# A Mamba-2 scan whose decay difference and mask are accumulated in PSUM, with heads in column pairs

## The chip, the cores and the metric

The kernel runs on one core of one Trainium2 chip, in float32 with matmuls in fp32 and fp32r. The metric is the device time of an execution in microseconds, the median of several runs. A profiled execution of its own gives the engines' timelines.

## The reference

Four layers over 256 tokens of width 1024: layers 0 and 3 are Mamba-2 (SSD) mixers, layer 1 is sliding-window attention, layer 2 chunk attention; a mixture of 16 experts with top-2 routing follows each. The change touches the SSD mixer:

```
z, xbc, dt_raw = split(x @ w_in)                 # 2048 | 2048 + 2*4*128 | 32
xs, bs, cs = split(silu(conv4(xbc) + conv_b))
dt = softplus(dt_raw + dt_bias);  a = -exp(a_log);  xdt = xs * dt
acs = cumsum(dt * a)                             # per head (32 heads, 4 groups)
# per chunk of 64 in the reference, with the state h carried between chunks:
seg = acs[l] - acs[s];  decay = exp(where(s <= l, seg, -inf))
y   = einsum(C B^T per group, decay, xdt) + C h exp(acs)  + xs * d_skip
y   = y * silu(z);  y = y * rsqrt(mean(y*y per group) + eps) * norm_w
out = y @ w_out
```

The kernel does not chunk: over all 256 tokens it forms M = exp(acs[l] - acs[s]) * (C B^T), masked to s <= l, and y = M^T xdt. That is the same sum.

## The kernel before

Each engine has its own instruction stream, written out by hand, with semaphores between them; an engine executes its stream in order. T = 256 tokens lie in the free dimension, 128 source tokens s in the partitions. The lower triangle of M for one head has SC = 384 columns: 256 for the first block of 128 sources, 128 for the second.

An SSD layer goes like this. `project_in` makes 20 units of 256 channels (12 of xbc, then 8 of z), each of 48 fp32r matmuls of 128x256 (L407). ScalarE splits each weight tile into a high part (L784), VectorE makes the low part (L1032); ScalarE evacuates each unit, z with silu (L840). VectorE does the convolution beside it. After unit 3, TensorE makes the cumulative sums: three matmuls (L450 to L452) give `acs` by source token as a column for each head, two more give it by target token as a row. The rows go to `acT` in high and low parts (64 partitions), the columns to `dts[:, 7]`. After unit 11, TensorE makes C B^T for the four groups; VectorE masks it with `triu` into `cbm` (L1155, L1156). After unit 19 the 32 transposes of xs (L477) run, four to a bank, eight banks' worth; VectorE multiplies each bank by dt into `xdt` (L1161).

Then the scan over 32 heads, with three buffers (`HB = 3`) of each tile:

- TensorE `bc(h)` (L487): one fp32r matmul with the one-hot column `pick` as weights writes acs[l] of head h into all partitions of bank h % 3. It waits for `seg_sb` of head h - 3.
- VectorE (L1193, L1195): subtracts acs[s] and takes the minimum with 0, in two pieces, into `seg`.
- ScalarE (L846): exp into `dec`.
- GpSimd (L1420): `dec` times `cbm` into `mm_`.
- TensorE `yh(h)` (L500, L501): two fp32 matmuls with 64 columns of `xdt` as weights (256 and 128 moving columns). Even heads write partitions 0 to 63 of their bank, odd heads 64 to 127.
- For every four heads VectorE `gating` (L1169, L1171, two tiles of two instructions each) adds the skip term and multiplies by silu(z), placed behind the subtraction of head 4k + 1. ScalarE squares (L871) behind exp of head 4k + 2. TensorE `sumsq` (L511: four fp32 matmuls, 8 records) follows heads 12, 20 and 28; VectorE `mean_square` (L1175) takes it up.

Each fp32 matmul shows as two records in the trace, an fp32r matmul as one.

After the last head VectorE does gating 14 and 15, the reciprocal of group 0's root (`group_root`, L1180, after ScalarE's L864), the products of tiles 0 to 3 (`group_norm`, L1184) and the low parts (L1037). `project_out` (L423) begins when all 16 gated tiles are done, since its output takes the banks of y, and when the first low part is there.

GpSimd issues the loads of the layer norm's gains behind its part of the scan; SyncE's queue brings all weights.

## Time and profile before

| | before |
|---|---|
| runs, median (lowest to highest) | 1529.13 us (1528.3 to 1532.02), three runs |
| profiled execution, time | 1527.99 us |
| its span | 1526.2 us |
| mean granted TensorE clock | 0.869 of full |
| TensorE busy | 1334.3 us, 87% of the span |
| VectorE, ScalarE, GpSimd busy | 668.8, 507.7, 82.4 us |

The granted clock is the share of TensorE's full speed (2.4 GHz) that the chip grants; the records know two levels, 1.00 and 0.50. Busy is the time with an instruction of the program at work; a matmul's end is modelled, so starts tell more than durations. The mark `[x <-E line]` behind a row is the idle time of the engine before it and what ended it, "issue" where nothing in the profile did. In the shapes, `64*128` is weights of 64 rows and 128 columns. `arena` is the memory that holds `dec`, `mm_`, `cbm`, `xdt` and others; `ps` is PSUM.

### The profile page before, as it was taken

The page shows a single profiled execution, that of the slowest core. Times are in us where ns is not written, and L with a number is a line of the kernel's source. Part 1 is how long each engine was busy: PE and PEld are TensorE (multiplying, and loading weights), DVE is VectorE, ACT ScalarE, POOL GpSimd, SP SyncE. Part 2 cuts the span into 40 slices and gives each one's busy share as a digit, 9 for nine tenths or more (in the row PEclk, how much of TensorE's full clock was granted, in tenths as well). Part 3 has the DMA queues.
Part 4 walks back from the last instruction along what each step waited for, and adds up shares of the span by engine and source line. Part 5 has one row for each costly group of instructions (what it writes and reads, how often), then busy time and mean ns, then how long its engine had stood idle before and what let it go on. Part 6 is the DMA issues. An engine that isn't in the chain of part 4 may idle for free.

```text
span 1526.2 us, 18231 instructions
## 1 busy us (share of the span) xinstructions
PE 1334.3 (87%) x7008; PEld 920.3 (60%) x7008; DVE 668.8 (44%) x1385; ACT 507.7 (33%) x910; POOL 82.4 (5%) x110
## 2 busy tenths in 40 slices
PE   6999879699968886999598887999799989879995
PEld 6998457544457454544497455544499955655542
DVE  3985657511154436111441435211479556663113
ACT  3554334222134332211242332221355433432221
POOL 1000520000010000000000000000000025000000
PEclk8999789699978567999799567899899978978998
DMA  7445003689922017699462118499435420074991
GB/s 290 167 169 191 1 1 123 263 332 424 401 83 84 0 33 298 269 418 424 101 211 94 38 50 324 191 413 425 174 129 184 167 83 1 30 301 169 409 426 70
DMA packets 48328, 303.75 MB, mean 199 GB/s; under 512 B 6850, under 2 KB 10114, under 8 KB 13170
## 3 DMA queue, kind: packets, MB, share of 16 engines
q1 hardware_dynamic: 44848, 291.00, 48.4%
q0 software_dynamic: 3104, 11.14, 2.7%
q8 instruction: 56, 0.92, 0.2%
q10 hardware_dynamic: 290, 0.44, 0.1%
q14 instruction: 30, 0.25, 0.0%
HBM read 299.94 MB, written 2.62 MB: 198 GB/s over the span
## 4 chain that ended last, share of the span: by engine, by line
PE 73%; DVE 11%; issue 9%; ACT 4%; POOL 2%; DMA 1%; DVEq 0%; POOLq 0%; ACTq 0%
PE ps L407 15%; PE ps L656 14%; PE ps L423 8%; PE ps L683 8%; PE ps L639 5%; PE ps L693 4%; PE ps L549 2%; PE ps L585 2%; PE ps L605 2%; PE ps L500 2%; PE ps L568 2%; POOL arena L1420 1%; PE ps L567 1%; DVE x L1077 1%; DVE tile_lo L1032 1%
## 5 line engine op out<-in xcount | busy, mean ns | idle before, releaser
L407 PE MATMUL ps<-xt_parts,tile_hi 128*128 128x256 f32 x1696 | 311.4, 285 | 17.5 <-DVE tile_lo L1032 17.2
L407 PEld LDWEIGHTS ps<-xt_parts,tile_hi 128*128 128x128 f32 x1696 | 267.6, 193 | 19.9 <-issue 14.8
L1032 DVE TENSOR_TENSOR tile_lo<-ring,tile_hi 128x1024 fp32r<-128x1024 f32 x154 | 188.2, 1224 | 166.4 <-ACT tile_hi L784 164.9
L784 ACT ACTIVATE tile_hi<-ring 128x1024 fp32r<-128x1024 f32 x154 | 163.0, 1063 | 236.1 <-PE ps L407 162.5
L407 PE MATMUL ps<-xt_parts,tile_lo 128*128 128x256 f32 x848 | 240.6, 284 | 0.0
L656 PE MATMUL ps<-ring,xg 128*64 128x512 f32 x1024 | 225.4, 592 | 0.0
L407 PEld LDWEIGHTS ps<-xt_parts,tile_lo 128*128 128x128 f32 x848 | 163.3, 193 | 0.0
L656 PEld LDWEIGHTS ps<-ring,xg 128*64 128x64 f32 x1024 | 73.4, 137 | 143.8 <-issue 143.7
L423 PE MATMUL ps<-tile_hi,lhs_parts 128*128 128x512 f32 x384 | 128.8, 413 | 16.7 <-issue 11.3
L1370 DVE TENSOR_TENSOR y_lo<-ps,y_hi 128x512 fp32r<-128x512 f32 x64 | 44.3, 692 | 202.8 <-ACT y_hi L980 202.8
L683 PE MATMUL ps<-ring,hT 128*64 128x512 f32 x512 | 116.9, 598 | 3.8 <-ACT hT L975 3.8
L1360 DVE SCALAR_TENSOR_TENSOR hbuf<-sil,gate_slot,ps 128x256 f32<-128x256 f32 x32 | 15.4, 481 | 195.4 <-ACT sil L968 195.4
L423 PEld LDWEIGHTS ps<-tile_hi,lhs_parts 128*128 128x128 f32 x384 | 75.6, 197 | 41.5 <-issue 20.9
L393 PE MATMUL ps<-ident,x 128*128 128x128 f32 x128 | 31.1, 426 | 66.2 <-DVE x L1077 56.7
L1420 POOL TENSOR_TENSOR arena<-arena 128x384 f32<-128x384 f32 x64 | 62.7, 996 | 341.7 <-ACT arena L846 336.3
L968 ACT ACTIVATE sil<-ps 128x256 f32<-128x256 f32 x32 | 12.3, 385 | 202.8 <-PE ps L656 202.8
L423 PE MATMUL ps<-tile_lo,lhs_parts 128*128 128x512 f32 x192 | 78.6, 410 | 0.0
L639 PE MATMUL ps<-disp,x_hi 128*128 128x256 f32 x256 | 61.5, 325 | 14.6 <-DVE disp L1338 12.7
L683 PEld LDWEIGHTS ps<-ring,hT 128*64 128x64 f32 x512 | 33.9, 136 | 63.7 <-issue 54.8
L393 PEld LDWEIGHTS ps<-ident,x 128*128 128x128 f32 x128 | 25.3, 224 | 72.0 <-DVE x L1077 62.5
L980 ACT ACTIVATE y_hi<-ps 128x512 fp32r<-128x512 f32 x64 | 38.2, 598 | 82.8 <-PE ps L683 82.8
L1128 DVE SCALAR_TENSOR_TENSOR arena<-arena,par 128x256 f32<-128x256 f32 x144 | 63.3, 481 | 1.7
(225 smaller groups left out, 1777.2 us busy)
## 6 DMA issues: line engine op xcount, KB each, us to landing
ring<-in_moe_w SPq DMA_DIRECT2D x192, 1024.0 KB, 9.4
ring<-in_ssd_w_in SPq DMA_DIRECT2D x40, 1024.0 KB, 4.9
ring<-in_ssd_w_out SPq DMA_DIRECT2D x16, 1024.0 KB, 4.8
ring<-in_ca_w_in SPq DMA_DIRECT2D x12, 1024.0 KB, 9.7
ring<-in_swa_w_in SPq DMA_DIRECT2D x6, 1024.0 KB, 11.3
ring<-in_swa_w_out SPq DMA_DIRECT2D x4, 1024.0 KB, 4.9
ring<-in_ca_w_out SPq DMA_DIRECT2D x4, 1024.0 KB, 4.8
ln_gb<-in_ln_mix_g POOLq DMA_DIRECT2D x4, 512.0 KB, 4.2
```

The costliest lines, as they stand in the source:

```text
L393: t = pe.transpose(ps[k // 2][:, c:c + P], x[:, tt, k * P:k * P + P], ident[:])
L407: t = pe.matmul(ps[pg % 4][:, c * T:c * T + T], w[:, c, k * P:k * P + P], xt_parts[:, part, k, :], start=k == 0 and m == 0, stop=k == KT - ...
L423: t = pe.matmul(ps[4 + 2 * tt + half][:, :], lhs_parts[:, ct % LB, part, tok], w[:, ct % 2, c], start=ct == 0 and n == 0, stop=ct == n_ct ...
L639: t = pe.matmul(o, src[:, tt, k * P:k * P + P], disp[:, tt, 4 * q:4 * q + 4, :].rearrange("p e c -> p (e c)"), start=m == 0 and tt == 0, s ...
L656: t = pe.matmul(ps[0][e * CAP:e * CAP + CAP, :], xg[:, (p // 2) % 2, k, c:c + CAP], w[:, (k % 4) * 512:(k % 4) * 512 + 512], start=k == 0, ...
L683: t = pe.matmul(ps[1 + half][e * CAP:e * CAP + CAP, :], hT[:, f, e * CAP:e * CAP + CAP], w[:, c:c + 512], start=f == 0, stop=f == FT - 1)
L693: t = pe.matmul(ps[4 + 2 * tt + half][:, :], sel[:, p, tt * P:tt * P + P], y[:, p % 2, half * 512:half * 512 + 512], start=False, stop=Fal ...
L784: act.activation(hi, w, ACT.Copy).then_inc(S["tile_hi"], 1)
L1032: dve.tensor_tensor(lo, w, hi.bitcast(F32), ALU.subtract).then_inc(S["tile_lo"], 1)
L1128: ins = dve.scalar_tensor_tensor(dst, src, w, dst, ALU.mult, ALU.add)
L1370: dve.tensor_tensor(y_lo[:, p % 2, c], ps[1 + half][:, :], y_hi[:, p % 2, c].bitcast(F32), ALU.subtract)\
L1420: pool.tensor_tensor(mm_[:, h % HB, :], dec[:, h % HB, :], cbm[:, h // HPG, :], ALU.mult)\
```

## The change

`bc(h)` now accumulates four fp32r matmuls in its bank: the broadcast of acs[l] as before; the identity times `below`, which is 0 where s <= l and -1e30 elsewhere; and twice `acT` as weights with a broadcast column of `minus` (-1 at head h) as moving operand, which subtracts acs[s]. ScalarE takes exp straight from PSUM, and the bank is free behind it. VectorE multiplies by `cbm`, now an unmasked copy of C B^T; the subtraction, `seg` and GpSimd's part are gone, and so are the three matmuls for the column sums. Two heads' products are issued alternately, first blocks of both, then second blocks. `HB` is 4. Two banks of transposes of xs and their scalings follow each of the z units 15 to 18 instead of all behind unit 19. `ones_g` carries the factor of the mean. At the end of the scan, group 0's root and its four products come ahead of gating 14 and 15, and on ScalarE the high parts of tiles 0 to 2 ahead of the squares of tiles 14 and 15. `xdt` and `cbm` move to memory behind the parts of x that the z units read; `dec` and `mm_` take that memory. Left out below: the semaphore's name, counts of `zeroed` in later waits, and GpSimd's loop over layers.

```diff
-HB = 3
+HB = 4
...
+        minus = sb("minus", [2 * NH, NH], F32R)
+        below = sb("below", [P, SC], F32R)
+        ones_g = sb("ones_g", [P, P])
...
-        xdt = take(TT * DI)
-        assert top[0] == XDT_AT + TT * DI
-        xdt = xdt.rearrange("p (a c) -> p a c", a=TT)
-        cbm = take(NG * SC)
-        cbm = cbm.rearrange("p (g c) -> p g c", g=NG)
-        seg = take(HB * SC).rearrange("p (g c) -> p g c", g=HB)
+        assert top[0] == XDT_AT
         dec = take(HB * SC).rearrange("p (g c) -> p g c", g=HB)
         mm_ = take(HB * SC).rearrange("p (g c) -> p g c", g=HB)
+        xdt = take(TT * DI, XDT_AT + 2 * KT * T).rearrange("p (a c) -> p a c", a=TT)
+        cbm = take(NG * SC).rearrange("p (g c) -> p g c", g=NG)
...
-                pe.matmul(ps[5][:, 0:NH], triu[:, 0:P], da[:, 0, :], start=True, stop=True)
-                pe.matmul(ps[5][:, NH:2 * NH], ones[:, :], da[:, 0, :], start=True, stop=False)
-                pe.matmul(ps[5][:, NH:2 * NH], triu[:, 0:P], da[:, 1, :], start=False, stop=True)
...
-                pe.wait_ge(S["cum_sb"], 2 * (j + 1))
+                pe.wait_ge(S["cum_sb"], j + 1)
                 for g in range(NG):
                     bt, c_t = cv[:, CT_X + g, :], cv[:, CT_X + NG + g, :]
                     pe.matmul(ps[4 + g][:, 0:T], bt[:, 0:P], c_t[:, :], start=True, stop=True)
...
                         .then_inc(S["cb_ps"], 1)
                 for n in range(12, 20):
                     project_in(L, n)
-
-                pe.wait_ge(S["conv_done"], j * CT_BC + 24)
-                for q in range(8):
-                    tt, c4 = q % 2, q // 2
-                    if q < 4:
-                        pe.wait_ge(S["cb_sb"], NG * j + q + 1)
-                    else:
-                        pe.wait_ge(S["xdt_sb"], 8 * j + q - 3)
-                    for c in range(4):
-                        t = pe.transpose(ps[4 + q % 4][:, c * P:c * P + P], cv[:, 4 * c4 + c, tt * P:tt * P + P], ident[:])
-                    t.then_inc(S["xs_ps"], 1)
-
+                    if n < 15:
+                        continue
+                    if n == 15:
+                        pe.wait_ge(S["conv_done"], j * CT_BC + 24)
+                    for q in range(2 * (n - 15), min(8, 2 * (n - 15) + 2)):
+                        tt, c4 = q % 2, q // 2
+                        if q < 4:
+                            pe.wait_ge(S["cb_sb"], NG * j + q + 1)
+                        else:
+                            pe.wait_ge(S["xdt_sb"], 8 * j + q - 3)
+                        for c in range(4):
+                            t = pe.transpose(ps[4 + q % 4][:, c * P:c * P + P], cv[:, 4 * c4 + c, tt * P:tt * P + P], ident[:])
+                        t.then_inc(S["xs_ps"], 1)
                 def bc(h):
                     if h == 0:
                         pe.wait_ge(S["proj_free"], pg0 + 20)
+                        pe.wait_ge(S["zeroed"], 11)
                     if h >= 3:
-                        pe.wait_ge(S["seg_sb"], 2 * (j * NH + h - 2))
-
-                    pe.matmul(ps[h % 3][:, 0:SC], pick[:, h:h + 1].to_broadcast([2 * NH, P]), acT[:, :],
-                              start=True, stop=True).then_inc(S["bc_ps"], 1)
+                        pe.wait_ge(S["dec_sb"], j * NH + h - 2)
+
+                    o = ps[h % 3][:, 0:SC]
+                    pe.matmul(o, pick[:, h:h + 1].to_broadcast([2 * NH, P]), acT[:, :], start=True, stop=False)
+                    pe.matmul(o, ident_r[:, :], below[:, :], start=False, stop=False)
+                    pe.matmul(o[:, 0:T], acT[:, 0:P], minus[:, h:h + 1].to_broadcast([2 * NH, T]), start=False, stop=False)
+                    pe.matmul(o[:, T:SC], acT[:, P:T], minus[:, h:h + 1].to_broadcast([2 * NH, P]), start=False, stop=True)\
+                        .then_inc(S["bc_ps"], 1)
                 def yh(h):
+
                     b = 4 + (h // 4) % 4
                     if h == 0:
                         pe.wait_ge(S["xdt_sb"], 8 * (j + 1))
                     if h % 4 == 0 and h >= 16:
                         pe.wait_ge(S["y2_sb"], j * CT_X + 2 * (h // 4 - 3))
-                    pe.wait_ge(S["m_sb"], j * NH + h + 1)
-                    lo = DH * (h % 2)
+                    pe.wait_ge(S["m_sb"], j * NH + h + 2)
                     c = T * ((h % 4) // 2)
-                    o = ps[b][lo:lo + DH, :]
-                    pe.matmul(o[:, c:c + T], xdt[:, 0, h * DH:h * DH + DH], mm_[:, h % HB, 0:T], start=True, stop=False)
-                    t = pe.matmul(o[:, c + P:c + T], xdt[:, 1, h * DH:h * DH + DH], mm_[:, h % HB, T:SC],
-                                  start=False, stop=True)
-                    t.then_inc(S["y_ps"], 1)
+                    for block in range(2):
+                        for e in (h, h + 1):
+                            o = ps[b][DH * (e % 2):DH * (e % 2) + DH, c + block * P:c + T]
+                            t = pe.matmul(o, xdt[:, block, e * DH:e * DH + DH], mm_[:, e % HB, block * T:block * P + T],
+                                          start=block == 0, stop=block == 1)
+                            if block == 1:
+                                t.then_inc(S["y_ps"], 1)
                 def sumsq(g):
...
                         pe.wait_ge(S["ss_sb"], j * NG + g)
                     for c in range(4):
                         pe.wait_ge(S["sq_sb"], j * CT_X + 4 * g + c + 1)
-                        t = pe.matmul(ps[3][:, (g % 2) * T:(g % 2) * T + T], ones[:, :], sq[:, c, :],
+                        t = pe.matmul(ps[3][:, (g % 2) * T:(g % 2) * T + T], ones_g[:, :], sq[:, c, :],
                                       start=c == 0, stop=c == 3)
                     t.then_inc(S["ss_ps"], 1)
                 for h in range(3):
                     bc(h)
-                for h in range(NH):
-                    if h + 3 < NH:
-                        bc(h + 3)
+                for h in range(0, NH, 2):
+                    for e in (h + 3, h + 4):
+                        if e < NH:
+                            bc(e)
                     yh(h)
...
-                    act.wait_ge(S["seg_sb"], 2 * (j * NH + h + 1))
+                    act.wait_ge(S["bc_ps"], j * NH + h + 1)
                     if h >= HB:
                         act.wait_ge(S["m_sb"], j * NH + h - HB + 1)
-                    act.activation(dec[:, h % HB, :], seg[:, h % HB, :], ACT.Exp).then_inc(S["dec_sb"], 1)
+                    act.activation(dec[:, h % HB, :], ps[h % 3][:, 0:SC], ACT.Exp).then_inc(S["dec_sb"], 1)
...
                 for g in range(NG - 1):
                     root(j, g)
-                square(j, 7)
                 for ct in range(3):
                     lhs_high(L, sz, ct, "yn_sb", j * CT_X + ct + 1)
+                square(j, 7)
...
+            dve.tensor_scalar(ones_g[:, :], ones[:, :], float(NG) / DI, None, ALU.mult).then_inc(S["zeroed"], 1)
+            for n in range(2):
+                dve.tensor_scalar(minus[n * NH:n * NH + NH, :], ident[0:NH, 0:NH], -1.0, None, ALU.mult).then_inc(S["zeroed"], 1)
+            for lo_c, hi_c in ((0, T), (T, SC)):
+                dve.tensor_scalar(below[:, lo_c:hi_c], triu[:, 0:hi_c - lo_c], 1.0, -NEG, ALU.subtract, ALU.mult).then_inc(S["zeroed"], 1)
             dve.wait_ge(S["par_in"], 16)
...
+                def scaled(q):
+                    tt, c4 = q % 2, q // 2
+                    dve.wait_ge(S["xs_ps"], 8 * j + q + 1)
+                    dve.tensor_tensor(xdt[:, tt, 512 * c4:512 * c4 + 512].rearrange("p (h c) -> p h c", c=DH),
+                                      ps[4 + q % 4][:, :].rearrange("p (h c) -> p h c", c=DH),
+                                      dt_v[:, tt, 8 * c4:8 * c4 + 8].unsqueeze(2).to_broadcast([P, 8, DH]), ALU.mult)\
+                        .then_inc(S["xdt_sb"], 1)
...
-                        dve.tensor_copy(dts[:, 7, :], ps[5][:, 0:TT * NH]).then_inc(S["cum_sb"], 1)
...
-                            dve.tensor_tensor(cbm[:, g, 0:T], ps[4 + g][:, 0:T], triu[:, :], ALU.mult)
-                            dve.tensor_tensor(cbm[:, g, T:SC], ps[4 + g][:, T:SC], triu[:, 0:P], ALU.mult).then_inc(S["cb_sb"], 1)
-                dt_v = dts[:, 0, :].rearrange("p (a h) -> p a h", a=TT)
-                for q in range(8):
-                    tt, c4 = q % 2, q // 2
-                    dve.wait_ge(S["xs_ps"], 8 * j + q + 1)
-                    dve.tensor_tensor(xdt[:, tt, 512 * c4:512 * c4 + 512].rearrange("p (h c) -> p h c", c=DH),
-                                      ps[4 + q % 4][:, :].rearrange("p (h c) -> p h c", c=DH),
-                                      dt_v[:, tt, 8 * c4:8 * c4 + 8].unsqueeze(2).to_broadcast([P, 8, DH]), ALU.mult)\
-                        .then_inc(S["xdt_sb"], 1)
-
+                            dve.tensor_copy(cbm[:, g, :], ps[4 + g][:, 0:SC]).then_inc(S["cb_sb"], 1)
+                    for q in range(2 * (n - 15), min(8, 2 * (n - 15) + 2)):
+                        if q >= 0:
+                            scaled(q)
...
-                    dve.tensor_scalar(gsum[:, g, :], ps[3][:, (g % 2) * T:(g % 2) * T + T], 1.0 / (DI // NG), EPS,
-                                      ALU.mult, ALU.add).then_inc(S["ss_sb"], 1)
+                    dve.tensor_scalar(gsum[:, g, :], ps[3][:, (g % 2) * T:(g % 2) * T + T], EPS, None,
+                                      ALU.add).then_inc(S["ss_sb"], 1)
...
-                acs = dts[:, 7, :].rearrange("p (a h) -> p a h", a=TT)
-                dve.wait_ge(S["cum_sb"], 2 * (j + 1))
+                dve.wait_ge(S["cb_sb"], NG * (j + 1))
                 for h in range(NH):
-                    dve.wait_ge(S["bc_ps"], j * NH + h + 1)
+                    dve.wait_ge(S["dec_sb"], j * NH + h + 1)
                     if h >= HB:
-                        dve.wait_ge(S["dec_sb"], j * NH + h - HB + 1)
-                    dve.tensor_scalar(seg[:, h % HB, 0:T], ps[h % 3][:, 0:T], acs[:, 0, h:h + 1], 0.0,
-                                      ALU.subtract, ALU.min).then_inc(S["seg_sb"], 1)
-                    dve.tensor_scalar(seg[:, h % HB, T:SC], ps[h % 3][:, T:SC], acs[:, 1, h:h + 1], 0.0,
-                                      ALU.subtract, ALU.min).then_inc(S["seg_sb"], 1)
+                        dve.wait_ge(S["y_ps"], j * NH + h - HB + 1)
+                    dve.tensor_tensor(mm_[:, h % HB, :], dec[:, h % HB, :], cbm[:, h // HPG, :], ALU.mult)\
+                        .then_inc(S["m_sb"], 1)
                     if h % 4 == 1 and h >= 4:
                         gating(2 * (h // 4) - 2)
                         gating(2 * (h // 4) - 1)
                     if h in (15, 23, 31):
                         mean_square(h // 8 - 1)
-                gating(14)
-                gating(15)
                 group_root(0)
                 for ct in range(4):
                     group_norm(ct)
+                gating(14)
+                gating(15)
...
-            def ssd(L):
-                j = occ[L]
-                for h in range(NH):
-                    pool.wait_ge(S["dec_sb"], j * NH + h + 1)
-                    pool.wait_ge(S["cb_sb"], NG * (j + 1))
-                    if h >= HB:
-                        pool.wait_ge(S["y_ps"], j * NH + h - HB + 1)
-                    pool.tensor_tensor(mm_[:, h % HB, :], dec[:, h % HB, :], cbm[:, h // HPG, :], ALU.mult)\
-                        .then_inc(S["m_sb"], 1)
```

## Rows read from the trace of the kernel before

**Rows 1.** Windows of stages: start:end, us, busy (instructions) by engine, clock, DMA, GB/s.

```profile
145.00:150.60 5.60, 4.27 (x35) 3.34 (x33) 4.27 (x7) 2.83 (x3) 0.00 (x0) 1.00 0.53 189
150.60:211.80 61.20, 52.56 (x185) 28.99 (x184) 36.56 (x99) 22.05 (x50) 31.29 (x32) 0.80 0.02 8
1235.50:1298.20 62.70, 56.23 (x185) 30.68 (x184) 36.66 (x98) 21.98 (x50) 31.36 (x32) 0.76 0.02 7
```

**Rows 2.** Windows at half clock: two scans' starts, one in between, attention heads.

```profile
153.00:166.00 13.00, 11.91 (x28) 5.96 (x29) 6.77 (x20) 4.07 (x9) 6.19 (x7) 0.50 0.00 1
173.50:176.50 3.00, 3.00 (x9) 1.50 (x7) 0.00 (x0) 0.45 (x1) 2.51 (x3) 0.50 0.00 0
1238.50:1262.00 23.50, 22.34 (x55) 11.10 (x55) 11.65 (x33) 7.58 (x17) 12.74 (x13) 0.50 0.00 0
484.00:554.00 70.00, 59.26 (x168) 32.78 (x168) 32.48 (x120) 26.52 (x97) 0.00 (x0) 0.50 0.00 1
```

**Rows 3.** Timeline at full clock: start, us, engine, line, what [idle before].

```profile
167.73 0.44 PE L487 MATMUL ps<-acT,pick 64*128 64x384 f32 x1
168.90 0.44 PE L487 MATMUL ps<-acT,pick 64*128 64x384 f32 x1
173.14 1.03 PE L500 MATMUL ps<-arena 128*64 128x256 f32 x2 [1.20 <-POOL arena L1420]
```

**Rows 4.** Timeline at half clock: two successive heads' broadcasts.

```profile
158.31 0.69 PE L487 MATMUL ps<-acT,pick 64*128 64x384 f32 x1
160.39 0.69 PE L487 MATMUL ps<-acT,pick 64*128 64x384 f32 x1
```

**Rows 5.** Timeline of layer 2's attention at half clock, 128 rows then 64.

```profile
843.18 0.42 PE L577 MATMUL ps<-ident,arena 128*128 128x128 f32 x1
843.53 0.79 PE L567 MATMUL ps<-arena 64*128 64x128 f32 x2
```

**Rows 6.** Pieces of the chain that ended last: start, us, what, count.

```profile
68.33 28.55 PE ps L407 x240
321.22 6.87 PE ps L656 x32
```

**Rows 7.** The same chain at the cumulative sums.

```profile
48.11 0.22 PE ps L452 x2
```

**Rows 8.** Timeline between the last z unit and the scan, layer 0.

```profile
144.97 1.91 PE L477 MATMUL ps<-ident,arena 128*128 128x128 f32 x16
146.20 0.58 ACT L840 ACTIVATE arena<-ps 128x512 f32<-128x512 f32 x1
147.47 4.87 DVE L1161 TENSOR_TENSOR arena<-ps,arena 128x512 f32<-128x512 f32 x8
150.59 0.79 PE L487 MATMUL ps<-acT,pick 64*128 64x384 f32 x3
```

**Rows 9.** Groups of layer 0's scan: count, busy, mean ns, idle before.

```profile
L1420 POOL TENSOR_TENSOR arena<-arena 128x384 f32<-128x384 f32 x32 | 31.3, 996 | 172.3 <-ACT arena L846 170.0 <-PE ps L501 2.1
L846 ACT ACTIVATE arena<-arena 128x384 f32<-128x384 f32 x32 | 16.1, 517 | 39.6 <-DVE arena L1195 38.6 <-POOL arena L1420 0.6
L1171 DVE TENSOR_TENSOR arena<-arena 128x256 f32<-128x256 f32 x14 | 6.2, 441 | 0.5
```

**Rows 10.** Timeline of the end of layer 0's scan.

```profile
205.71 2.81 PE L511 MATMUL ps<-arena,ones 128*128 128x256 f32 x8
211.06 1.03 ACT L864 ACTIVATE arena<-arena 128x256 f32<-128x256 f32 x3
211.78 0.48 DVE L1169 SCALAR_TENSOR_TENSOR arena<-arena,par,ps 128x256 f32<-128x256 f32 x1 [2.79 <-PE ps L501]
213.48 1.74 DVE L1180 RECIPROCAL arena<-arena 128x256 f32<-128x256 f32 x1
215.26 1.67 DVE L1184 SCALAR_TENSOR_TENSOR arena<-arena,par 128x256 f32<-128x256 f32 x4
217.37 0.76 PE L423 MATMUL ps<-tile_hi,lhs_parts 128*128 128x512 f32 x1 [5.63 <-issue]
```

11 lines of the change are left out of this document (5 added, 6 removed).

## The prediction

> **What bounds the kernel now.** I read the granted clock and the busy time of each engine by stage first, then the two scans engine by engine, then their two ends. The change touches the two layers with a scan (layers 0 and 3) and hardly anything else. From the first broadcast of the decay to the last head's product the scans take 61.2 and 62.7 us [rows 1], and TensorE is busy for most of that, with a mean granted clock of 0.80 and 0.76. So in these stages the price of a TensorE instruction and the level at which it runs both count. Each four heads are a ring: TensorE broadcasts, VectorE subtracts, ScalarE takes exp, GpSimd multiplies, TensorE contracts, and the gating on VectorE stands ahead of the next subtraction. GpSimd needs 31.3 us for 32 products, and ScalarE sat idle 38.6 us on VectorE's subtraction [rows 9]. At full clock and without stalls a head takes TensorE 1.17 us (167.73 to 168.90), at half clock 2.08 us (158.31 to 160.39) [rows 3, 4]; 61.2 / 32 is 1.91 us. The rest is stalls and three sums of squares.
>
> The clock is the second thing to see. Layer 0's scan starts at half (1.2 GHz) for 13 us, layer 3's for 23.5 us, in both with TensorE almost never idle, and the attention heads of layer 1 stay at half for all of 70 us [rows 2]. Between them the level is full (2.4 GHz).
>
> **TensorE's work per head, from rows.** Three broadcasts in one form take (0.79 - 0.44) / 2 = 0.175 us from start to start [rows 8], for 384 fp32r columns; 256 columns take 28.55 / 240 = 0.119 us [rows 6]. In the fp32 product of a head (256 and 128 columns, two records each) 768 columns go over half of the array's columns. The expert matmuls alternate two 64-column halves: 32 records of 512 columns in 6.87 us [rows 6], so 1536 columns of two heads take 0.644 us side by side; one alone takes the same 0.644 for its 768. Then a head of 1.17 us leaves 1.17 - 0.175 - 0.644 = 0.35 us for two changes of form (64 rows by 128 columns to 128 by 64, and back), 0.175 each. At half clock the columns double (0.32 and 1.29) and 2.08 leaves 0.47, 0.235 each. A change in the number of rows alone costs as well: from L577 to L567 0.35 us pass at half clock [rows 5], of which 128 fp32 columns are 0.21.
>
> **What is added on TensorE.** bc(h) becomes four matmuls: pick (64 rows), identity times mask (128 rows), and twice the cumulative sum times minus (64 rows). That is 0.175 + 0.175 + 0.119 + 0.12 (128 columns, bounded by the row of 256, since the load of weights sets it) and two changes, 0.35: 0.94 us against 0.175. A broadcast as a moving operand isn't in the trace; the nearest is the broadcast weight of pick, which costs nothing extra, and a second pass over these columns would be the other end, 0.24 a head; I take zero.
>
> **What is saved there.** Two heads' products go side by side: 0.644 + 0.35 = 0.994 us a pair against 2 x 0.994. A pair of heads costs 2 x 0.94 + 0.994 = 2.87 us at full clock (1.44 a head, more than the 1.17 of now, less than 1.91), and at half clock 2 x (0.97 + 0.47) + 1.29 + 0.47 = 4.64 us.
>
> **The other engines.** GpSimd's 996 ns a head and VectorE's two subtractions go. VectorE gets the product of 384 elements, between 0.44 us (256 elements) and 0.61 (4.87 / 8, 512 elements), so about 0.55 [rows 8, 9]; with pipelining four of them and a gating (four instructions, 211.78 to 213.48, 1.70 us) [rows 10] are some 3.7 us, against 5.7 of TensorE for four heads. ScalarE reads exp from PSUM: 0.52 now, 0.58 for 512 from PSUM at most [rows 8, 9]. Both have slack, and gating no longer stands ahead of what TensorE needs next: four broadcasts and one pair (4.7 us) come before the pair that waits for it. So the bound becomes TensorE throughout, unstalled.
>
> From the first bc to the end of the third sum of squares: 32 x 0.94 = 30.1, 15 pairs 14.9, three sums of eight records at 0.215 and a change, 5.7; together 50.7 us. Behind it: squares, exp and the load of the table until the root at 211.06, 2.5 us after that sum (208.52); a root 0.4, reciprocal 1.74, four products 1.67, gating 1.70, one lhs part 0.42: 8.5 us to the first L423, against 217.37 - 208.52 = 8.85 [rows 10]. The new order there (norm ahead of gating 14 and 15) is thus worth 0.4 us; late next is the same gating. Sum 59.2 us. Before: 217.37 - 150.59 = 66.8 in layer 0, and 1.5 more in layer 3 [rows 1]. Saved at full clock: 7.6 and 9.1.
>
> **The moved and small edits.** The 32 transposes stand between the z units, at 1.91 / 16 each 3.8 us more of TensorE's path before the last unit; VectorE's eight scalings (4.87 us) [rows 8] hide under units that leave it idle over half. The last silu ends 1.8 us behind the last z matmul (144.97 to 146.78), and bc waits for it. 3.8 + 1.8 + 0.1 against 150.59 - 144.97 = 5.6: nothing, 0.1 lost each. If that cover failed, it would cost up to 4.9. The table of exp is loaded behind that silu, as now, while three bc (2.8 us) are at work. The three matmuls of the old column sums were on the chain, the last of them with 0.22 us [rows 7]: at most 0.66 a layer, I take 0.6, 1.2 together. The mask copy and the new constants lie beside work. Nothing is moved on the DMA queues; GpSimd's loads of gains are issued earlier, behind semaphores that they wait for anyway.
>
> At full clock throughout: 7.6 + 9.1 + 1.2 - 0.2 = 17.7 us less, 1528.0 (the profiled execution, span 1526.2 and 1.8 around it) to 1510.3, on the median of the runs (1.1 above it) 1511.4.
>
> **What the clock makes of it.** TensorE waits 1.9 us for the last silu right before the scan, where now a stretch of short bursts brings the clock down. At 173 us pauses that end with 1.20 us in front of L500 were followed by half clock [rows 2, 3]. I expect half clock at the start of both scans, four times in five. The question is how soon it rises. In the old scan it took 13 and 23.5 us; in attention, whose work is as full of changes of form as the new bc, it never rose among the heads. The new products run two halves at once, which nothing in the trace shows at half clock.
>
> The Trainium skill (TensorE: Matmul & The Clock Gate, Why this matters for your kernels) holds that the engine keeps its full clock unless a pause between bursts is far longer than 1.9 us; by that rule the scan starts at full clock and rival 1 holds. The rows at 173 us speak against it.
>
> **Forecast.** Half clock for some 12 us in each scan (as in layer 0 now, two or three bc longer or shorter), then full. At half clock 2.87 / 4.64 = 0.62 of the work is done, so 12 x 0.38 = 4.6 us are lost each: 17.7 - 9.2 = 8.5 us less than now, 1520.6 us. With 7 to 17 us at half: 1516.8 to 1524.5. Chance 0.47.
>
> **Rival 1, full clock from the start**: the pause is too short, 1511.4 us. For it: the 5.6 us of the transposes, with TensorE busy for 4.27 of them, pass at full clock now [rows 1]. Chance 0.14.
>
> **Rival 2, slower: the clock doesn't rise before the first sum of squares** (h = 12, eight full-array matmuls back to back, behind which it rose at 207 us). Half clock then covers 17 bc, 7 pairs and the sum: 17 x 1.44 + 7 x 1.76 + 3.7 = 40.5 us against 24.9 at full, 15.6 lost in each scan: -17.7 + 31.2 = 13.5 more, 1542.6 us. For it: the 23.5 us of layer 3 and the 70 us of attention. It decides from some 23 us at half clock in each scan (17.7 / 2 / 0.38). Chance 0.31; with one scan of each kind the time is near 1530, which makes most of "no change".
>
> **Rival 3, the halves don't overlap** between scan heads as they do among the experts: 0.644 a pair, 10.3 a scan, 20.6 on the forecast: 1541.2. Against it: the same form, banks and halves as L656. Chance 0.04. The remaining 0.04 is another engine in the ring (VectorE's product at 0.61 and gating late), a few us.
>
> Range 1510 to 1545: from rival 1 to rival 2 with the moving broadcast's bound. The forecast's own range is 1516 to 1525. Faster by over 0.3% (4.6 us, about what a measurement of this kernel tells from no change) 0.53: rival 1, most of the forecast. Within 0.3% 0.15: its slow end and one scan of each kind. Slower 0.32.
>
> **What would show it.** bc's four matmuls from start to start near 0.94 us at full clock, with gaps ahead of the identity and of the first sum; y pairs at 0.64; VectorE and ScalarE never released last in front of a y product in steady state; no GpSimd in the scan; scan lengths of 51 to 70 us that go with how long the clock stood at half. It is wrong if bc costs under 0.8 (changes free) or over 1.2, if pairs take 1.3, if TensorE waits on m_sb in each four heads, or if the z units become longer by more than their transposes.

## The result and the profile after

| | before | after |
|---|---|---|
| runs, median (lowest to highest) | 1529.18 us (1528.3 to 1532.02), four runs | 1545.81 us (1545.39 to 1547.58), four runs |
| profiled execution, time and span | 1527.99, 1526.2 us | 1546.16, 1544.4 us |
| mean granted clock | 0.869 | 0.860 |
| TensorE, VectorE, GpSimd busy | 1334.3, 668.8, 82.4 us | 1362.5, 658.5, 19.6 us |

The ratio is 1.0108, 95% interval [1.009, 1.0125]: slower by 16.6 us, where 8.5 us less were forecast. First the page of after, its busy times and its chain by engine:

```profile
span 1544.4 us, 18392 instructions
PE 1362.5 (88%) x7188; PEld 943.6 (61%) x7188; DVE 658.5 (43%) x1316; ACT 506.8 (33%) x910; POOL 19.6 (1%) x46
PE 82%; DVE 11%; ACT 4%; issue 2%; DMA 1%; DVEq 0%; POOL 0%; ACTq 0%; POOLq 0%
```

The chain of before, by engine:

```profile
PE 73%; DVE 11%; issue 9%; ACT 4%; POOL 2%; DMA 1%; DVEq 0%; POOLq 0%; ACTq 0%
```

GpSimd has left the scan, and the chain runs through TensorE for 82% of the span (73% before), with 2% "issue" (9% before). So most stalls did go: TensorE is idle for 2.15 us of layer 0's scan of 70.3 us below, against 8.64 of 61.2 us in [rows 1]. The windows of after, in order: the wait for the last silu, layer 0's scan, its stretch at half clock, the one at full; layer 3's scan and its stretch at half. Columns as in [rows 1]:

```profile
149.30:150.90 1.60, 0.00 (x0) 0.00 (x0) 0.49 (x1) 1.56 (x3) 0.00 (x0) 1.00 0.04 15
150.90:221.20 70.30, 68.15 (x280) 40.87 (x280) 30.48 (x64) 22.45 (x49) 0.00 (x0) 0.73 0.05 15
153.80:191.10 37.30, 37.30 (x119) 21.85 (x119) 12.52 (x26) 7.82 (x17) 0.00 (x0) 0.50 0.06 23
191.30:221.90 30.60, 27.81 (x152) 17.10 (x150) 16.90 (x37) 13.10 (x31) 0.00 (x0) 1.00 0.00 1
1247.30:1318.80 71.50, 69.47 (x280) 41.41 (x280) 30.47 (x64) 22.57 (x49) 0.00 (x0) 0.71 0.05 15
1249.50:1290.20 40.70, 40.70 (x126) 23.55 (x125) 12.92 (x27) 8.90 (x20) 0.00 (x0) 0.50 0.06 24
```

These answer to [rows 1, 2]. In 37.3 and 40.7 us at half clock TensorE is never idle. Before, the scans began with 13 and 23.5 us at half. The half clock set in 2.8 and 2.1 us behind bc(0), and the level came back to full only 2.4 and 4.6 us behind the start of the first sum of squares (188.85 and 1285.70).

Where the 18.2 us of span come from, by first starts: from the first bc to the first L423, 76.17 against 66.78 us in layer 0 (+9.4) and 77.30 against 68.40 in layer 3 (+8.9). All the rest of the program together comes to -0.1, in pieces of +0.3 (ahead of layer 0's scan), +1.5 (between the scans), +0.6 (layer 3's units) and -2.5 (behind it).

A pair of heads (two bc and their y) at half clock, then one at full, in TensorE's timeline of after:

```profile
168.90 0.69 PE L487 MATMUL ps<-acT,pick 64*128 64x384 f32 x1
169.52 0.69 PE L488 MATMUL ps<-below,ident_r 128*128 128x384 f32 x1
170.13 0.58 PE L489 MATMUL ps<-minus,acT 64*128 64x256 f32 x1
170.51 0.31 PE L490 MATMUL ps<-minus,acT 64*128 64x128 f32 x1
...
172.41 1.55 PE L505 MATMUL ps<-arena 128*64 128x256 f32 x8
173.89 0.69 PE L487 MATMUL ps<-acT,pick 64*128 64x384 f32 x1
...
208.90 0.44 PE L487 MATMUL ps<-acT,pick 64*128 64x384 f32 x1
...
211.76 0.43 PE L487 MATMUL ps<-acT,pick 64*128 64x384 f32 x1
```

168.90 to 173.89 is 4.99 us at half clock, 208.90 to 211.76 is 2.86 us at full. The eight records of L505 are both heads of a pair. The other engines, groups of layer 0's scan, which answer to [rows 9]:

```profile
L1206 DVE TENSOR_TENSOR arena<-arena 128x384 f32<-128x384 f32 x32 | 17.4, 555 | 30.6 <-ACT arena L852 24.8 <-PE ps L505 5.7
L852 ACT ACTIVATE arena<-ps 128x384 f32<-128x384 f32 x32 | 14.9, 485 | 21.0 <-PE ps L490 21.0
```

VectorE waits for exp, and exp waits for bc's last matmul (L490): TensorE alone sets the pace.

### The profile page after: what moved, and what is told of

Read it like the earlier page. It is cut to its first block, busy times and chain, and to the rows that moved or that the text cites. A ratio compares the mean times of both kernels' runs of the same rounds, so it can differ in the third digit from the quotient of the medians.

```text
span 1544.4 us, 18392 instructions
## 1 busy us (share of the span) xinstructions
PE 1362.5 (88%) x7188; PEld 943.6 (61%) x7188; DVE 658.5 (43%) x1316; ACT 506.8 (33%) x910; POOL 19.6 (1%) x46
## 4 chain that ended last, share of the span: by engine, by line
PE 82%; DVE 11%; ACT 4%; issue 2%; DMA 1%; DVEq 0%; POOL 0%; ACTq 0%; POOLq 0%
PE ps L407 19%; PE ps L662 14%; PE ps L423 8%; PE ps L689 7%; PE ps L645 5%; PE ps L699 4%; PE ps L555 2%; PE ps L505 2%; PE ps L591 2%; PE ps L488 2%; PE ps L611 2%; PE ps L487 2%; PE ps L574 2%; PE ps L489 2%; PE ps L573 1%
## 5 line engine op out<-in xcount | busy, mean ns | idle before, releaser
L407 PE MATMUL ps<-xt_parts,tile_hi 128*128 128x256 f32 x1696 | 317.6, 288 | 17.2 <-DVE tile_lo L1043 17.1
L407 PEld LDWEIGHTS ps<-xt_parts,tile_hi 128*128 128x128 f32 x1696 | 271.4, 195 | 19.5 <-issue 14.7
L423 PE MATMUL ps<-tile_hi,lhs_parts 128*128 128x512 f32 x384 | 129.6, 415 | 17.1 <-DVE arena L1185 11.7
L423 PEld LDWEIGHTS ps<-tile_hi,lhs_parts 128*128 128x128 f32 x384 | 76.2, 198 | 42.1 <-DVE arena L1185 12.1
L423 PE MATMUL ps<-tile_lo,lhs_parts 128*128 128x512 f32 x192 | 79.1, 412 | 0.0
L645 PEld LDWEIGHTS ps<-disp,x_hi 128*128 128x128 f32 x256 | 43.2, 209 | 32.4 <-issue 16.2
```

Source lines behind the costliest of these rows:

```text
L407: t = pe.matmul(ps[pg % 4][:, c * T:c * T + T], w[:, c, k * P:k * P + P], xt_parts[:, part, k, :], start=k == 0 and m == 0, stop=k == KT - ...
L423: t = pe.matmul(ps[4 + 2 * tt + half][:, :], lhs_parts[:, ct % LB, part, tok], w[:, ct % 2, c], start=ct == 0 and n == 0, stop=ct == n_ct ...
L645: t = pe.matmul(o, src[:, tt, k * P:k * P + P], disp[:, tt, 4 * q:4 * q + 4, :].rearrange("p e c -> p (e c)"), start=m == 0 and tt == 0, s ...
```

## The experiments

The theory after this first profile: the sum at full clock holds, and what the change lost is the half clock at the start of its scans. The rivals: the mix of bc and y is too slow at any clock; or one part (mask, pairs, moved transposes, tail) costs by itself. "Scan" below is from the first bc to the first L423. The ratio is to the kernel before in the same job (medians there 1529.96, 1532.96, 1531.96 and 1531.95 us).

| run | median us | ratio, 95% interval | scans, us |
|---|---|---|---|
| e1_dense | 1519.93 | 0.9940 [0.9915, 0.9965] | 63.81, 63.81 |
| e2_rows128 | 1489.30 | 0.9743 [0.9699, 0.9786] | 49.19, 49.19 |
| e3_no_mask | 1509.87 | 0.9863 [0.9820, 0.9906] | 62.80, 60.61 |
| e4_pairs_only | 1532.55 | 1.0012 [0.9992, 1.0031] | 68.28, 67.99 |
| e5_all_64_rows | 1513.30 | 0.9871 [0.9810, 0.9932] | 62.47, 61.31 |
| e6_rows128_single | 1489.88 | 0.9724 [0.9674, 0.9774] | 49.25, 49.25 |
| e7_rows128_turn_back | 1491.66 | 0.9729 [0.9677, 0.9780] | 49.09, 49.11 |
| e8_before_rows128 | 1523.00 | 0.9933 [0.9908, 0.9958] | 65.04, 64.79 |
| e9_dense_in_wait | 1513.20 | 0.9923 [0.9880, 0.9965] | 60.05, 60.06 |
| e10_before_dense | 1526.41 | 0.9974 [0.9947, 1.0002] | 64.82, 64.86 |
| e11_rows128_old_tail | 1489.37 | 0.9746 [0.9705, 0.9787] | 49.01, 48.99 |
| e12_merged | 1492.26 | 0.9759 [0.9719, 0.9799] | 49.42, 49.45 |
| e13_change_again | 1546.21 | 1.0102 [1.0066, 1.0138] | 76.15, 77.30 |
| e14_no_wait | 1545.57 | 1.0096 [1.0062, 1.0130] | 75.38, 75.40 |
| e15_rows128_no_wait | 1495.99 | 0.9775 [0.9740, 0.9810] | 52.58, 52.58 |

### The clock by itself

**e1_dense**: unread matmuls, 4 ahead of bc(0) and 8 behind bc(2).

```diff
+                def dense(n):
+                    for _ in range(n):
+                        pe.matmul(ps[7][:, 0:T], ones[:, :], triu[:, :], start=True, stop=True)
+                pe.wait_ge(S["xdt_sb"], 8 * (j + 1))
+                dense(4)
                 for h in range(3):
                     bc(h)
+                dense(8)
```

> The changed kernel with matmuls added whose result nobody reads: four of ones times triu (128 rows, 128 by 256, fp32) into bank 7 while TensorE would wait for the last silu, and eight more behind bc(2). Theory (the clock is what is lost: it falls at the start of the scan and rises only with a dense full-array burst): the scan then runs at full clock from the burst on, bc(0) to the first L423 is about 59.2 + 3.4 = 63 us instead of 76.2 and 77.3, the run about 1546 - 28 = 1518 us, the first sum of squares about 12 us earlier. Rival (the mix of bc and y brings the clock down by itself, whatever goes before it): half clock again soon behind the burst, 3.4 to 7 us more in each scan, 1553 to 1560 us.

Measured 1519.93 us. Work was added, and the run became 26 us shorter. Windows of the scans of e1_dense, up to the last y:

```profile
152.60:210.60 58.00, 55.86 (x297) 35.24 (x296) 30.33 (x64) 22.30 (x49) 0.00 (x0) 1.00 0.06 19
1235.30:1293.20 57.90, 55.76 (x296) 35.19 (x296) 30.25 (x64) 22.20 (x49) 0.00 (x0) 1.00 0.06 19
```

Full clock throughout. So the mix of bc and y, begun behind these dense matmuls, doesn't bring the level down in this run.

**e9_dense_in_wait**: `dense(8)` left out, `dense(4)` kept; its eight records start at 150.76 and bc(0) at 152.62, so they fill the wait and cost nothing.

> The changed kernel with only the four unread matmuls ahead of bc(0), in the 1.7 us in which TensorE waits for the last silu; no eight behind bc(2). Theory A (what brings the clock down is the wait, with the few bc behind it): full clock in the whole scan without the price of the eight, 60.4 us from bc(0) to the first L423, 1513 us. Theory B (the mix of 64-row bc and y brings it down by itself; the eight behind bc(2) held it in the first run): half from a little later than without, until the first sum of squares, 70 to 75 us, 1535 to 1543 us.

The profiled execution is theory A to the microsecond, with a clock of 1.00 in both scans:

```profile
152.70:206.80 54.10, 51.96 (x280) 32.12 (x280) 30.22 (x64) 22.18 (x49) 0.00 (x0) 1.00 0.06 20
1231.50:1285.60 54.10, 51.96 (x280) 32.16 (x280) 30.25 (x64) 22.18 (x49) 0.00 (x0) 1.00 0.06 21
```

Against after, the scans differ by 76.17 - 60.05 = 16.1 and 77.30 - 60.06 = 17.2 us, together 33.4, against 33.0 by which the whole spans differ: this is what the clock took. But of ten executions six took 1512.4 to 1513.2 us (mean clock 0.889 to 0.890) and four 1525.6 to 1531.2 (0.871 to 0.874). These four left no profile; they took 12 to 18 us more, about what one scan at half would cost (16.1 or 17.2), but that is inferred. Four dense matmuls often suffice, twelve did in all nine executions.

**e14_no_wait**: is it the empty wait for the last silu (1.69 us idle ahead of bc(0))? Here bc(0) doesn't wait for the last silu, and nothing is added.

```diff
-                    if h == 0:
-                        pe.wait_ge(S["proj_free"], pg0 + 20)
...
+                    if h < 3:
+                        pe.wait_ge(S["proj_free"], pg0 + 17 + max(n for n in range(4) if (pg0 + n) % 4 == (h + PROJ0[L]) % 3))
...
-                    o = ps[h % 3][:, 0:SC]
+                    o = ps[(h + PROJ0[L]) % 3][:, 0:SC]
```

> The changed kernel with the banks of bc turned by layer, so that bc(0), bc(1) and in layer 0 bc(2) lie in banks that are free when the last z unit ends and don't wait for the last silu; no work is added. Theory A (the empty wait of 1.7 us brings the clock down): full clock in the scans, 1513 us. Theory B (the 64-row bc and y do, for their work per time is too thin; dense matmuls ahead of them only help for a while): half clock from some us later, 1535 to 1545 us; bc(0) itself starts 1.7 us earlier, but TensorE then waits for exp, whose table is loaded behind the silu, so that the gain of its own is under 1 us a scan.

1545.57 us, theory B (the profiled execution was the shortest of four, 1538.77 us). TensorE's timeline of e14_no_wait:

```profile
147.76 0.28 PE L407 MATMUL ps<-xt_parts,tile_hi 128*128 128x256 f32 x1
147.97 0.44 PE L488 MATMUL ps<-acT,pick 64*128 64x384 f32 x1
...
151.53 0.44 PE L488 MATMUL ps<-acT,pick 64*128 64x384 f32 x1 [0.47 <-ACT arena L853]
```

And its windows:

```profile
147.90:153.00 5.10, 4.62 (x20) 2.76 (x18) 2.65 (x4) 4.34 (x7) 0.00 (x0) 1.00 0.30 85
153.20:187.20 34.00, 34.00 (x112) 19.86 (x112) 11.60 (x24) 6.87 (x16) 0.00 (x0) 0.50 0.05 19
1245.50:1279.40 33.90, 33.90 (x111) 19.82 (x112) 11.55 (x24) 6.83 (x15) 0.00 (x0) 0.50 0.05 19
```

The z unit's matmuls go over into bc without a gap, the longest idle until the level falls is 0.47 us, and it falls some 5 us into the bc all the same. So the fall doesn't need the wait ahead of bc(0). The Trainium skill (TensorE: Matmul & The Clock Gate, Why this matters for your kernels) puts drops of the clock in the middle of a kernel down to long idle gaps between bursts of matmuls. This trace disagrees, since half clock came with gaps of 0.47 us at most.

Nor is it enough that dense matmuls run ahead: here the z unit's fp32r matmuls run straight into bc and the level falls, while in e9_dense_in_wait eight fp32 records between the same z unit and the same bc held it in at least six of ten. Five bc then followed without idle time, where here 0.47 us was idle. Whether the kind of matmul or the idle time decides, no run separates.

**e13_change_again**: the changed kernel once more.

> The changed kernel itself once more, on another chip and in the same job as the next two. If its clock falls at the start of the scans in every execution, all times lie within 3 us of 1546. If the level there is a matter of chance, as it is with four dense matmuls in the wait, its times fall into groups down to some 1530 (one scan at full) or 1513 us (both).

1545.22 to 1548.56 us in four executions, the scans as in the first profile: by their times, the fall came in all eight executions of the changed kernel.

**e10_before_dense**: `for _ in range(8)` of the same matmul behind bc(2) of the kernel before.

> The kernel before with eight unread matmuls of ones times triu behind its bc(2). Theory (the ring through VectorE, ScalarE and GpSimd sets its time, so full clock gives it little): 3.4 us more of TensorE against at most 4 us less in each scan, 1525 to 1536 us. Rival (its scan loses as much by the clock as that of the changed kernel): 13 and 23.5 us of half clock at 0.9 us a head gone, 4 and 9 us less net in the two scans, 1515 us.

1526.41 us, an interval that takes in 1. The scans run at a clock of 0.91 and 0.92 (0.80 and 0.76 in [rows 1]) and are only 2.0 and 3.5 us shorter. The added matmuls delay the first y by 1.6 us, so from there on the gain is 3.6 and 5.2 us, against 16.1 and 17.2 in the changed kernel. There the ring sets most of the time, and it is the change that makes the kernel depend on the clock.

### The forms of bc

**e2_rows128**: zeros in rows 64 to 127.

```diff
-        pick = sb("pick", [2 * NH, NH], F32R)
-        minus = sb("minus", [2 * NH, NH], F32R)
+        pick = sb("pick", [P, NH], F32R)
+        minus = sb("minus", [P, NH], F32R)
-        acT = mix_ctx.enter_context(nc.sbuf_tensor("acT", [2 * NH, SC], F32R))
+        acT = mix_ctx.enter_context(nc.sbuf_tensor("acT", [P, SC], F32R))
+                for lo_c, hi_c in ((0, T), (T, SC)):
+                    link(dve.tensor_scalar(acT[2 * NH:P, lo_c:hi_c], triu[2 * NH:P, 0:hi_c - lo_c], 0.0, None, ALU.mult))
```

> The changed kernel with acT, pick and minus padded to 128 rows with zeros, so that all four matmuls of bc have one form (two small copies of zeros more on VectorE per scan). Theory (two changes in the number of rows per bc cost 0.175 us each at full and 0.235 at half clock): 17 x 0.47 + 15 x 0.35 = 13 us less in each scan, 1520 us. If the clock also rises earlier because TensorE is denser, down to 1500. Rival (a change of the number of rows costs nothing, the pitch of 0.37 us is set by something else, such as the length of the moving operand or the load of weights): within 2 us of 1546.

1489.30 us, better than either end of what was expected, and 2.6% faster than the kernel before. Windows of e2_rows128, the wait and the scan:

```profile
149.40:151.00 1.60, 0.00 (x0) 0.00 (x0) 0.48 (x1) 1.55 (x3) 0.00 (x0) 1.00 0.01 5
151.00:194.30 43.30, 39.96 (x280) 32.21 (x280) 29.52 (x64) 21.60 (x49) 0.00 (x0) 1.00 0.07 25
```

TensorE's timeline of e2_rows128:

```profile
151.65 0.40 PE L487 MATMUL ps<-acT,pick 128*128 128x384 f32 x1
151.88 0.34 PE L488 MATMUL ps<-below,ident_r 128*128 128x384 f32 x1
152.06 0.27 PE L489 MATMUL ps<-minus,acT 128*128 128x256 f32 x1
152.16 0.22 PE L490 MATMUL ps<-minus,acT 128*128 128x128 f32 x1
152.22 0.39 PE L487 MATMUL ps<-acT,pick 128*128 128x384 f32 x1
...
154.92 0.44 PE L487 MATMUL ps<-acT,pick 128*128 128x384 f32 x1
...
157.01 0.44 PE L487 MATMUL ps<-acT,pick 128*128 128x384 f32 x1
...
182.24 0.45 PE L487 MATMUL ps<-acT,pick 128*128 128x384 f32 x1 [0.73 <-ACT arena L852]
```

Two things at once. A bc takes 152.22 - 151.65 = 0.57 us, where at the same clock it took 0.96 in e9_dense_in_wait (153.63 to 154.59): 0.39 for two changes in the number of rows. The scan is 60.05 - 49.19 = 10.9 us shorter at the same clock, 0.34 a head. In the last row TensorE waits for exp; such waits are 1.46 us of the scan now. And the level stays at full with the same idle 1.69 us ahead of bc(0), so that wait alone doesn't bring it down either. The Trainium skill (TensorEngine Tiling (Array Packing), Key Properties) says that a switch of tiling mode drains the engine; the 0.39 us agree.

**e5_all_64_rows**: `pe.matmul(o, ident_r[0:2 * NH, :], below[0:2 * NH, :], ...)`, no change of rows in bc either.

> The changed kernel with the identity and the mask cut to their first 64 rows, so that all four matmuls of bc have 64 rows, with the same columns as ever; exp has a scale of 0.001 to stay finite. The output has half of the mask only. Against the version with 128 rows throughout it differs in the number of rows alone. Theory A (the changes of form are what keeps the clock down): full clock in the whole scan as there, bc(0) to the first L423 about 49 us, 1489 us. Theory B (matmuls of 64 rows themselves leave the clock at half): half until the first sum of squares, 17 x 0.97 + 7 x 1.76 + 3.7 = 32.5 us there and 29 us behind it, 62 us in all, 1514 us, more if it falls again.

1513.30 us, theory B. Two successive pairs of e5_all_64_rows at half clock, from TensorE's timeline:

```profile
160.50 0.69 PE L487 MATMUL ps<-acT,pick 64*128 64x384 f32 x1
...
164.30 0.69 PE L487 MATMUL ps<-acT,pick 64*128 64x384 f32 x1
```

The window of that stretch:

```profile
153.40:183.90 30.50, 30.50 (x122) 23.52 (x121) 12.81 (x27) 8.00 (x19) 0.00 (x0) 0.50 0.08 33
```

A pair is 3.80 us instead of 4.99, so four changes of rows are 1.19 us at half clock, 0.30 each. The columns and the number of matmuls are those of e2_rows128, and within bc the rows don't change in either; what e5_all_64_rows keeps is a change of rows between bc and y. That one costs no time beyond the change of columns, which both have, as a pair behind the first sum shows, at full clock again:

```profile
186.04 0.44 PE L487 MATMUL ps<-acT,pick 64*128 64x384 f32 x1
...
188.12 0.44 PE L487 MATMUL ps<-acT,pick 64*128 64x384 f32 x1
```

A pair takes 2.08 us here and 2.09 in e2_rows128 (154.92 to 157.01). Nor does that change bring the level down: in layer 0 it fell at about 153.3 us, ahead of the first y (155.22), when three bc had run in 1.80 us (151.26 to 153.06), as in e2_rows128 (151.03 to 152.83). So up to the fall only the number of rows differed. With 64 rows the clock stood at half until the first sum of squares, with 128 (half of them zeros in three of the four matmuls) it never fell before the end of the products.

**e3_no_mask**: the line of L488 left out, three matmuls of 64 rows.

> Leaves out the mask (identity times below) in bc, and takes exp with a scale of 0.001 so that it stays finite: the output lacks the causal mask. bc is three matmuls of 64 rows. Theory: 0.175 + 0.35 us less a bc at full clock, 0.32 + 0.47 at half: 21 us less in each scan, 1503 us; the clock still rises only at the first sum of squares. Rival (changes are free): the columns of the mask alone, 0.175 and 0.32 us a bc, 8 us a scan, 1530 us.

1509.87 us, 7 more than expected: the clock fell anew behind the first sum, so that the scans stood at 0.67 and 0.69. With 64 rows the mask's columns cost nothing that the clock doesn't give back: 62.80 and 60.61 us without them, 62.47 and 61.31 with them (e5_all_64_rows).

**e8_before_rows128**: `acT` and `pick` of the kernel before with 128 rows.

> The kernel before, with acT and pick padded to 128 rows with zeros and nothing else of the change. Theory (a change in the number of rows costs TensorE 0.175 us at full clock, two per head, and 64-row work holds the clock down): the pitch of a head falls from 1.17 to some 0.82 us where TensorE sets it, the ring of the other engines then sets about 5 us per four heads (VectorE 4.5, GpSimd 4.0), 56 us from bc(0) to the first L423, some 20 us less than 1529. Rival (what costs there is the change in the number of columns, which stays; or the ring of the other engines was the bound anyway): within 3 us of 1529.

1523.00 us, 0.7% faster, between the two. The clock of its scans, up to the last y, is 0.89 and 0.88, yet they take 65.04 and 64.79 us: the groups of its scan show the ring.

```profile
L1425 POOL TENSOR_TENSOR arena<-arena 128x384 f32<-128x384 f32 x32 | 31.3, 999 | 172.0 <-ACT arena L848 171.5 <-PE ps L503 0.3
L502 PE MATMUL ps<-arena 128*64 128x256 f32 x64 | 23.1, 445 | 6.8 <-POOL arena L1425 6.8
```

GpSimd's product (999 ns) waits for exp, and the first y matmul for GpSimd: the padding is worth its full price only once the change has taken the ring away.

### The parts of the change

**e4_pairs_only**: bc, the clamp, GpSimd's product and the masked `cbm` as before, the rest of the change kept (exp works in place, since `seg` is gone).

```diff
-                    pe.matmul(o, pick[:, h:h + 1].to_broadcast([2 * NH, P]), acT[:, :], start=True, stop=False)
...
+                    pe.matmul(o, pick[:, h:h + 1].to_broadcast([2 * NH, P]), acT[:, :], start=True, stop=True)\
+                        .then_inc(S["bc_ps"], 1)
```

> The changed kernel with bc as before (pick alone), the difference and the clamp on VectorE, the product on GpSimd, the mask in cbm and the three column-sum matmuls back; what stays of the change is the y pairs, the moved transposes, the order of the tail and four buffers instead of three. Theory (the four matmuls of bc are what costs, directly and by the clock): TensorE needs 0.175 x 4 + 0.994 x 2 = 2.7 us per four heads at full clock, the ring about 5 (VectorE 4.5, GpSimd 4.0), bc(0) to L423 some 59 us, 1511 us. Rival (the pair waits for two products and the ring is as long as before): 66.8 us, within 3 us of 1528.

1532.55 us, near the rival (within 3 us of 1528). The pair waits for two of GpSimd's products (group of layer 0's scan), at a clock of 0.62:

```profile
L505 PE MATMUL ps<-arena 128*64 128x256 f32 (+1 forms) x128 | 23.3, 514 | 13.5 <-POOL arena L1434 13.5
```

Pairs alone give nothing; how much of that is the longer ring and how much the lower clock was not separated.

**e6_rows128_single**: `for e in (h, h + 1)` outside `for block in range(2)`.

> The version with 128 rows throughout, with the four matmuls of a pair in head order (both blocks of head h, then both of h + 1) instead of the two halves side by side. Theory (the halves overlap, worth 0.644 us a pair at full clock): 16 x 0.64 = 10.3 us more in each scan, 1489 + 20.6 = 1510 us. Rival 1 (TensorE overlaps them in either order, or in neither): 1489 us. Rival 2 (without the overlap the clock also falls): 1530 us and more.

1489.88 us, rival 1. TensorE's timeline of e6_rows128_single has the pair with the length of e2_rows128:

```profile
184.87 0.88 PE L505 MATMUL ps<-arena 128*64 128x256 f32 x8
185.68 0.44 PE L487 MATMUL ps<-acT,pick 128*128 128x384 f32 x1
```

0.81 us for 1536 columns of two heads; one after the other they would be 1.29 by the prediction's 0.644 each. They overlap in either order, so the interleaving adds nothing. That the two heads must stand next to each other, without a bc in between, is likely but no run tests it.

**e7_rows128_turn_back**: transposes and scalings behind the z units again.

> The version with 128 rows throughout, with the 32 transposes and their eight scalings back behind the last z unit. Theory (they cost 3.8 us between the units, and the wait for the last silu of 1.7 us comes on top; behind the units they take 5.6 us): within 1 us a scan, 1487 to 1491 us. Rival (the cover of the moved scalings and waits is incomplete between the units): 3 to 5 us less in each scan with them back, 1480 us. Other rival (the stretch of short bursts behind the units brings the clock down in the scan): 1500 us and more.

1491.66 us, and the first bc 5.28 us behind the last z matmul instead of 1.7 us behind it after units longer by their transposes. The move is worth nothing measurable.

**e11_rows128_old_tail**: gating 14 and 15 ahead of `group_root(0)`, the square ahead of `lhs_high`.

> The version with 128 rows throughout, with the old order behind the scan (gating 14 and 15 ahead of the norm of the first four, the square ahead of the first lhs parts). Theory: the end of the third sum of squares to the first L423 becomes 8.9 instead of 8.56 us, 0.3 to 0.4 more a scan, 1490 us. Rival (in a scan that is over sooner the gating and the squares ahead of the root are late): 1 to 3 us more a scan, up to 1495 us.

1489.37 us; the scans 49.01 and 48.99 against 49.19. So the new order is, if anything, the worse one by 0.2 us a scan. VectorE's timeline of after shows why: it now stands idle for the root where gating used to run.

```profile
221.48 1.75 DVE L1194 RECIPROCAL arena<-arena 128x256 f32<-128x256 f32 x1 [0.83 <-ACT arena L870]
```

### Beyond the version with 128 rows

**e12_merged**: two matmuls for the difference; GpSimd builds the stationary operand.

```diff
+                    pe.matmul(o, ident_r[:, :], below[:, :], start=True, stop=False)
+                    pe.matmul(o[:, 0:T], turned[:, h % 3, 0:P], acT[:, 0:T], start=False, stop=False)
+                    pe.matmul(o[:, T:SC], turned[:, h % 3, P:T], acT[:, T:SC], start=False, stop=True)\
...
+                    pool.tensor_scalar(turned[:, h % 3, :], acB[:, :].bitcast(F32), pick[:, h:h + 1], None, ALU.mult)\
```

> The version with 128 rows throughout and the difference in two matmuls instead of three: the moving operand has the cumulative sums in 64 rows and -1 in the other 64, the stationary one is ones and the cumulative sums, multiplied per head on GpSimd by the column of pick (256 elements a head, 0.7 us or less, GpSimd being idle). Theory: 0.175 us less a bc, 5.6 us less in each scan where TensorE sets it, 1478 us. Rival (VectorE, at 3.9 us per four heads of 4.4, becomes the bound): 1 to 3 us less in each scan, 1483 to 1487 us. Other rival (GpSimd and VectorE get in each other's way): slower than 1489 us.

1492.26 us, no gain. GpSimd's group in the scan of e12_merged:

```profile
L1434 POOL TENSOR_SCALAR turned<-acB,pick 128x256 fp32r<-128x256 f32 x27 | 29.2, 1096 | 85.1 <-PE ps L491 85.0
```

TensorE's timeline of e12_merged, the first matmuls of four bc:

```profile
163.76 0.44 PE L489 MATMUL ps<-below,ident_r 128*128 128x384 f32 x1
...
164.23 0.41 PE L489 MATMUL ps<-below,ident_r 128*128 128x384 f32 x1
...
165.55 0.44 PE L489 MATMUL ps<-below,ident_r 128*128 128x384 f32 x1
...
166.63 0.44 PE L489 MATMUL ps<-below,ident_r 128*128 128x384 f32 x1 [0.45 <-ACT arena L853]
```

A bc is as short as 0.47 us now, 0.10 less than in e2_rows128, but TensorE stands 0.45 us for exp to free a bank. Such waits for exp are 4.80 us of the scan, against 1.46 in e2_rows128: what the 32 bc save (3.2 us) it waits. The bound has moved into the ring of three banks; whether the banks or VectorE's product, slower beside GpSimd (594 ns instead of 553), set it was not separated. The level also stood at half for 3.3 us near the start of each scan (154.6 to 157.9 and 1223.0 to 1226.3), though every matmul of bc has 128 rows.

**e15_rows128_no_wait**: the banks of e14_no_wait on the version with 128 rows.

> The version with 128 rows throughout, with the same turn of the banks. The clock is at full in either. Theory (exp(0) and the first y are set by ScalarE: silu, table load, exp): 0.5 us less a scan at most, 1488 us. Rival (the wait is on the path in full): 1.7 us less a scan, 1486 us.

1495.99 us, worse than both expectations. Three bc are through early, and TensorE then stands for exp, as its timeline of e15_rows128_no_wait shows:

```profile
154.40 0.44 PE L488 MATMUL ps<-acT,pick 128*128 128x384 f32 x1 [1.84 <-ACT arena L853]
```

Behind that the level fell, with 128 rows in every matmul of bc. A window of it:

```profile
155.10:158.30 3.20, 3.20 (x16) 2.37 (x15) 1.75 (x4) 0.99 (x3) 0.00 (x0) 0.50 0.70 287
```

The bc are those of e2_rows128; what differs up to the fall is the idle time, which has moved from ahead of bc(0) to behind bc(2). So where TensorE stands idle counts for the level too, beside the rows.

## Why the prediction was wrong

**The step that failed** is "Half clock for some 12 us in each scan (as in layer 0 now, two or three bc longer or shorter), then full". It was 37.3 and 40.7 us. The length was taken from the old scan, whose bc has one 64-row matmul and whose y work follows each head. The new scan puts four matmuls ahead of each head, three of them of 64 rows. With that mix the clock fell every time and did not come back before the first full-array burst. e5_all_64_rows against e2_rows128 shows that the 64 rows decide it; e14_no_wait shows that it falls without the wait ahead of bc(0) too. Why dense matmuls in that wait mostly hold the level, and the dense z unit in e14_no_wait doesn't, stays open. What came is rival 2, given 0.31: 1542.6 us by its sum, 1545.8 measured, just outside the range.

**The size at half clock** was low as well: 4.64 us a pair against 4.99. The changes of form were taken as 0.235 us each, and a change of rows is 0.30: 0.25 of the 0.35 us that are missing, for the four in a pair's bc. So a microsecond at half does 2.86 / 4.99 = 0.573 of the work instead of 0.62; over 37.3 and 40.7 us this gives 15.9 and 17.4 us lost, against 16.1 and 17.2 measured. With 0.43 instead of 0.38 the 40.5 us of rival 2 would give 1546.2 us, within the range of the runs; that is partly luck, since it let the half clock begin with bc(0), and it began 2.8 and 2.1 us later.

**The sum at full clock held.** A pair 2.87 predicted, 2.86 measured; a bc 0.94 against 0.96, in which two errors cancel (the columns 0.57 for 0.59, of which the last 128 took 0.06 instead of 0.12; the two changes 0.39 for 0.35); from bc(0) to the end of the third sum 50.7 against 51.5 (e9_dense_in_wait, 152.62 to 204.12), to the first L423 59.2 against 60.05. Full clock throughout was 1511.4 us predicted and 1513.2 in six executions of e9_dense_in_wait. The moving broadcast costs nothing, VectorE's product took 555 ns (0.55), and TensorE was the bound nearly throughout, as forecast (2.15 us idle in layer 0's scan).

**Rival 1** was weighed by the wrong feature. The prediction asked whether a pause of 1.9 us brings the clock down. That alone doesn't decide: e2_rows128 has the pause (1.69 us) and keeps the level, e14_no_wait has none there and loses it. Idle time isn't without weight, though, as e15_rows128_no_wait shows, where the level fell behind 1.84 us of it.

**The halves overlap** (rival 3 out), but they also do in the old order within a pair (e6_rows128_single). **The moved transposes** are neutral, as forecast (e7_rows128_turn_back). **The tail** was forecast to gain 0.4 us and lost 0.2: the norm moved ahead of gating has to wait 0.83 us for its root, and the step didn't ask what VectorE would wait for once gating stood behind. The column sums' 1.2 us can't be seen among the pieces outside the scans, which vary by 1 to 2 us.

**Where the expected gain went**, then: (66.78 - 60.05) + (68.40 - 60.06) = 15.1 us were gained in the scans at full clock, and 33.4 us given back by the clock.
